# The back of a hybrid decoder block, from GLU to the output, with features instead of tokens on the partitions

## The diff under test

From GLU to the end everything is kept with features on the partitions and tokens along the free axis; x and the output are handed over in that layout (`xmT`, `out` as 128 x 16 x 1024), the host lays the weights out to match. Weights are always the stationary operand, 512 tokens the moving one.

- All weights go through one ring of five slots on POOL's queue, in the order of use. GLU: 4 blocks of two column tiles. Output projection: 8 blocks, loaded twice, once per token half (`g`). Gate and up: one block per chunk. Down: 16 blocks per part, in the first part loaded once for both halves, in the second once per half.
- The FFN is two parts of 22 chunks. `act` holds 22 chunks; a down tile sums 22 matmuls in PSUM.
- The gates are per-partition scalars in the eviction: `x1 = psum * gate + x1`. `segment` turns g1 and g2 onto the partitions like the shifts.
- The sums for the norms are made by squares on ScalarE, added on VectorE, summed over partitions by four fp32 matmuls with a column of ones (`tot`); the root's reciprocal is put on a diagonal and spread to all partitions by one fp32 matmul (`bc`). Both are units in TensorE's order. The first three gate/up chunks run their first token half ahead of the second.
- All eight PSUM banks rotate over the units, each with a `full` and a `free` semaphore.
- At the end ScalarE multiplies by the final norm's weight, VectorE and POOL by the spread root (11 and 5 tiles of 16 per half), SyncE stores 128 x 512 tiles.

```diff
+NRING = 5
+SLOT = 4096
+NHEAD = 3
+def gu_units(half):
+    fs = range(22 * half, 22 * half + 22)
+    head = [f for f in fs if f < NHEAD]
+    out = [(w, f, g) for g in range(2) for f in head for w in ("gate", "up")]
+    return out + [(w, f, g) for f in fs if f >= NHEAD for g in range(2) for w in ("gate", "up")]
+def dn_units(half):
+    if half == 0:
+        return [("dn", 0, ft, g) for ft in range(16) for g in range(2)]
+    return [("dn", 1, ft, g) for g in range(2) for ft in range(16)]
+def back_units():
+    u = glu_units() + wo_units(0) + wo_units(1) + gu_units(0) + dn_units(0) + gu_units(1) + dn_units(1)
+    u = put_after(u, ("wo", 1, 1), ("tot", 0))
+    u = put_after(u, ("wo", 4, 1), ("bc", 0))
+    u = put_after(u, ("up", 0, 0), ("tot", 1))
+    u = put_after(u, ("up", 1, 0), ("bc", 1))
+    u = put_after(u, ("dn", 1, 1, 1), ("tot", 2))
+    u = put_after(u, ("dn", 1, 3, 1), ("bc", 2))
+    return u + [("tot", 3), ("bc", 3)]
...
 def sp_program(nc, d, t, s):
-    for x, y in ((t.identf, d.ident), (t.pmask, d.pmask), (t.rnw, d.rnw), (t.bglu, d.bglu)):
+    for x, y in ((t.identf, d.ident), (t.pmask, d.pmask), (t.rnw, d.rnw), (t.bglu, d.bglu), (t.fnw, d.fnw), (t.onef, d.ones)):
...
     def segment(si):
-        dst = t.g1bc if seg == 2 else t.g2bc if seg == 5 else t.seg
+        dst = t.seg
...
-        if seg in (2, 5):
-            return
-        out = {0: t.sh1, 1: t.a1, 3: t.sh2, 4: t.a2}[seg]
+        out = {0: t.sh1, 1: t.a1, 2: t.g1, 3: t.sh2, 4: t.a2, 5: t.g2}[seg]
...
+def pool_back(nc, d, t, s):
+    for i, block in enumerate(BLOCKS):
+        if i >= NRING:
+            bank, n = WHERE[last_unit(BLOCKS[i - NRING])]
+            e.wait_ge(s.full[bank], n + 1)
+        e.dma_start(out=ring_view(t, block), in_=block_of(d, block)).then_inc(s.ring[i % NRING], 16)
...
+def pe_back(nc, d, t, s):
+        elif kind in ("gate", "up"):
+            _, f, g = unit
+            w = landed(("gu", f))
+            p, full = open_bank(unit)
+            for kc in range(16):
+                if f == 0 and kind == "gate":
+                    e.wait_ge(s.h2, 16 * g + kc + 1)
+                ins = e.matmul(p, w[:, int(kind == "up"), kc, :], t.h2[:, kc, tok(g)], start=(kc == 0), stop=(kc == 15))
+            ins.then_inc(full, 1)
+        elif kind == "dn":
+            w = landed(("dn", half, ft, g if half else 0))
+            if ft == 0 and g == 0:
+                freed_wait(e, s, gu_units(half)[-1])
+            for k in range(22):
+                ins = e.matmul(p, w[:, k, :], t.act[:, k, tok(g)], start=(k == 0), stop=(k == 21))
...
+def act_back(nc, d, t, s):
+    def shift(g):
+        for k in range(16):
+            e.activation(t.h2[:, k, tok(g)], t.tmp[i % 2][:], AF.Identity, bias=t.sh2[:, k:k + 1]).then_inc(s.h2, 1)
+    for g in range(2):
+        for k in range(16):
+            square(g, k, ("wo", k, g))
+            if g == 1 and k == 1:
+                root(0)
+            if g == 1 and k == 5:
+                shift(0)
+    root(1)
+    shift(1)
+    gates = [u for half in range(2) for u in gu_units(half) if u[0] == "gate"]
...
+def dve_back(nc, d, t, s):
+    def residual(unit, k, g, gate):
+        e.scalar_tensor_tensor(t.x1[:, k, tok(g)], p, gate[:, k:k + 1], t.x1[:, k, tok(g)], op0=ALU.mult, op1=ALU.add).then_inc(free_of(s, unit), 1)
+    def scaled(g):
+        p = full_wait(e, t, s, ("bc", g))
+        for k in range(16):
+            i = 16 * g + k
+            if i >= 2:
+                e.wait_ge(s.h2, i - 1)
+            e.scalar_tensor_tensor(t.tmp[i % 2][:], t.x1[:, k, tok(g)], t.a2[:, k:k + 1], p, op0=ALU.mult, op1=ALU.mult)
...
```

More of the change, by code:

```diff
@@ L180, in place @@
     t.yh = [t.y2[:, 0:512], t.y2[:, 512:1024]]
+    t.bank = [x[:] for x in t.p] + t.yh
     return t
@@ L268, in sp_program @@
     join(e, s.end3)
[L269 to L277, removed]
+    sp_back(nc, d, t, s)
 def pool_program(nc, d, t, s):
@@ L340, in pool_program @@
     join(e, s.end3)
[L341 to L358, removed]
+    pool_back(nc, d, t, s)
 def ada_bank(t, si, cg):
@@ L594, in pe_program @@
     join(e, s.end3)
[L595 to L616, removed]
@@ L786, in act_program @@
     join(e, s.end3)
[L787 to L803, removed]
-    join(e, s.end6)
-    for tt in range(8):
-        q = t.ssqf[:, tt:tt + 1]
-        e.activation(t.junkf[:], t.xres[:, tt, :], AF.Square, accum_out=q).then_inc(s.fsq, 1)
-        e.wait_ge(s.fms, tt + 1)
-        e.sqrt(q, q).then_inc(s.fsr, 1)
+    act_back(nc, d, t, s)
 def dve_norm(nc, t, n, tiles, src, ssq, rstd, xn, after):
@@ L1141, in dve_program @@
[L1141 to L1152 removed]
+    dve_back(nc, d, t, s)
@@ new lines, in tok, with full_wait, freed_wait, free_of @@
+def tok(g):
+    return slice(g * 512, (g + 1) * 512)
+def full_wait(e, t, s, name):
+    bank, n = WHERE[name]
+    e.wait_ge(s.full[bank], n + 1)
+    return t.bank[bank]
+def freed_wait(e, s, name):
+    bank, n = WHERE[name]
+    e.wait_ge(s.free[bank], n + 1)
+def free_of(s, name):
+    return s.free[WHERE[name][0]]
+def ring_view(t, block):
+    r = t.ring[SLOT_OF[block][0]]
+    if block[0] == "glu":
+        return r[:, 0:2048].rearrange("p (a b c) -> p a b c", a=2, b=8)
+    if block[0] == "dn":
+        return r[:, 0:2816].rearrange("p (a b) -> p a b", a=22)
+    return r[:].rearrange("p (a b c) -> p a b c", a=2, b=16)
@@ new lines, in block_of, with sp_back @@
+def block_of(d, block):
+    kind = block[0]
+    if kind == "glu":
+        return d.w_glu[block[1]]
+    if kind == "wo":
+        return d.w_out[block[1]]
+    if kind == "gu":
+        return d.w_gu[block[1]]
+    return d.w_dn[16 * block[1] + block[2]]
+def sp_back(nc, d, t, s):
+    e = nc.sync
+    for q in range(4):
+        e.dma_start(out=t.x1[:, 4 * q:4 * q + 4, :], in_=d.xmT[:, 4 * q:4 * q + 4, :]).then_inc(s.d_x1[q], 16)
+    for g in range(2):
+        for k in range(16):
+            if k in OUT_POOL:
+                e.wait_ge(s.outp, 5 * g + OUT_POOL.index(k) + 1)
+            else:
+                e.wait_ge(s.outd, 11 * g + OUT_DVE.index(k) + 1)
+            e.dma_start(out=d.out[:, k, tok(g)], in_=t.x1[:, k, tok(g)]).then_inc(s.d_out, 16)
+    e.wait_ge(s.d_out, 512)
@@ L1245 @@
         b, half = r // 2, r % 2
-        out[b, half * 1024:(half + 1) * 1024] = res.results[r]["out"]
+        out[b, half * 1024:(half + 1) * 1024] = unpack_core(res.results[r]["out"], r)
     return out
```

332 lines of the change are left out of this document (241 added, 91 removed).

## What the kernel has to compute

```python
mod = (cond @ w_ada + b_ada)[:, None, :]
sh1, sc1, g1, sh2, sc2, g2 = jnp.split(mod, 6, axis=-1)
h = rms_norm(x, norm1_w) * (1.0 + sc1) + sh1
q, k, v, g, u = split(h @ w_in)
ret_out = silu(g) * head_group_norm(retention(rotary(q), rotary(k), v))
ssm = s5_scan(u, ...)
ssm_g = gelu(ssm)
ssm_out = ssm_g * sigmoid(ssm_g @ w_glu + b_glu)
mix = concatenate([ret_out, ssm_out], axis=-1) @ w_out
x = x + g1 * mix
h = rms_norm(x, norm2_w) * (1.0 + sc2) + sh2
gate, up = split(h @ w_gate_up, 2)
x = x + g2 * ((silu(gate) * up) @ w_down)
return rms_norm(x, final_norm_w)
```

## Where the time went without the edit

| | us |
|---|---|
| two runs, median | 3192.1 (3191.09 to 3193.11) |
| profiled execution, span of its slowest core | 3207.6 |
| TensorE matmul busy in it | 2277.5 (71%) |
| VectorE busy | 1044.5 (33%) |
| ScalarE busy | 419.5 (13%) |
| POOL busy | 328.5 (10%) |
| share of the chain that ended last: TensorE, DMA, VectorE | 64%, 13%, 12% |

### Its profile

One profiled execution on the slowest core, in us unless ns is written; L12 is line 12 of the kernel. 1 busy time (PEld: TensorE's weight loads), 2 busy tenths in 40 slices (PEclk: granted clock), 3 DMA queues, 4 the chain that ended last, 5 costly groups with the idle time before them and its releaser, 6 DMA issues.

```text
span 3207.6 us, 28879 instructions; the slowest of 8 cores (3165.9 to 3207.6 us)
## 1 busy us (share of the span) xinstructions
PE 2277.5 (71%) x10376; PEld 1070.9 (33%) x10520; DVE 1044.5 (33%) x1644; ACT 419.5 (13%) x740; POOL 328.5 (10%) x486
## 2 busy tenths in 40 slices
PE   3343476575757590798886775898889888998893
PEld 1021235252525240333332332343334333343331
DVE  1111111212121108666663432223432343234415
ACT  0132201111111210111111104000000000000002
POOL 1011120111111000121221000000000000000000
PEclk7566578787878795555555886999899988998876
DMA  8988851111111110000003510441244223431323
GB/s 146 204 174 177 168 108 27 27 27 27 27 27 27 27 30 15 1 1 1 1 1 74 136 27 17 89 74 32 52 79 79 46 46 67 79 59 34 66 53 118
DMA packets 46796, 197.98 MB, mean 62 GB/s; under 512 B 6976, under 2 KB 7488, under 8 KB 38976
## 3 DMA queue, kind: packets, MB, share of 16 engines
q0 software_dynamic: 37152, 151.04, 27.4%
q1 hardware_dynamic: 9504, 45.07, 4.1%
HBM read 338.73 MB, written 8.39 MB: 108 GB/s over the span
## 4 chain that ended last, share of the span: by engine, by line
PE 64%; DMA 13%; DVE 12%; issue 5%; ACT 4%; POOL 1%; DVEq 0%; SPq 0%; ACTq 0%; POOLq 0%
PE psum L644 19%; PE psum L654 12%; DMA wada<-w_ada 7%; PE psum L548 7%; PE psum L470 6%; PE psum L456 5%; PE psum L615 4%; PE psum L522 3%; DVE wd L1134 3%; DMA wv<-w_in 2%; PE psum_y L584 2%; PE psum_y L559 1%; DVE state L901 1%; DVE wo L1107 1%; PE psum L395 1%
## 5 line engine op out<-in xcount | busy, mean ns | idle before, releaser
L644 PE MATMUL psum<-h2T,wgu 128*128 128x512 bf16 x2760 | 620.5, 385 | 11.2 <-DMA wgu<-w_gu 8.1
L654 PE MATMUL psum<-wd,act 128*128 128x512 bf16 x1379 | 394.9, 453 | 150.3 <-DVE wd L1134 146.9
L644 PEld LDWEIGHTS psum<-h2T,wgu 128*128 128x128 bf16 x2816 | 278.8, 99 | 351.1 <-issue 50.7
L1140 DVE TENSOR_TENSOR xres<-psum,xres 128x512 f32<-128x512 f32 x352 | 243.3, 691 | 204.8 <-PE psum L654 179.0
L654 PEld LDWEIGHTS psum<-wd,act 128*128 128x128 bf16 x1408 | 155.7, 113 | 389.4 <-issue 294.3
L1128 DVE TENSOR_TENSOR act<-psum,sgb 128x512 bf16<-128x512 f32 x88 | 60.9, 692 | 580.4 <-PE psum L644 580.4
L456 PE MATMUL psum<-h1T,wv 128*128 128x512 bf16 x752 | 173.3, 392 | 76.1 <-DMA wv<-w_in 75.4
L470 PE MATMUL psum<-wv,h1T 128*128 128x256 bf16 x1536 | 177.9, 281 | 67.2 <-DMA wv<-w_in 67.2
L803 ACT ACTIVATE sgb<-psum 128x512 bf16<-128x512 f32 x88 | 52.6, 597 | 1051.6 <-PE psum L644 1051.6
L470 PEld LDWEIGHTS psum<-wv,h1T 128*128 128x128 bf16 x1536 | 154.5, 101 | 90.5 <-issue 68.1
L353 POOL DMA_DIRECT2D wgu<-w_gu x88 | 46.6, 534 | 1147.9 <-PE psum L644 1017.2
(11 more groups left out here) (216 smaller groups left out, 2058.7 us busy)
## 6 DMA issues: line engine op xcount, KB each, us to landing
wada<-w_ada POOLq DMA_DIRECT2D x96, 512.0 KB, 10.4
wgu<-w_gu POOLq DMA_DIRECT2D x88, 512.0 KB, 7.1
wd<-w_dn POOLq DMA_DIRECT2D x44, 512.0 KB, 14.6
wv<-w_in POOLq DMA_DIRECT2D x16, 1024.0 KB, 11.7
xs<-xp SPq DMA_DIRECT2D x8, 1024.0 KB, 11.7
xs<-xm SPq DMA_DIRECT2D x8, 1024.0 KB, 17.4
xres<-xm SPq DMA_DIRECT2D x8, 1024.0 KB, 53.9
wo<-w_out POOLq DMA_DIRECT2D x4, 2048.0 KB, 25.4
```

The source lines that it names most:

```text
L644: ins = e.matmul(t.p[i % 6][:], t.wgu[(2 * f + j) % 4][:, kc, :], t.h2T[:, kc, g * 512:(g + 1) * 512], start=(kc == 0), stop=(kc == 15))
L654: ins = e.matmul(t.p[i % 6][:], t.act[part % 2][:, fi, tt * 128:(tt + 1) * 128], t.wd[m % 4][:, fi, :], start=(fi == 0), stop=(fi == 3))
L1140: e.tensor_tensor(t.xres[:, tt, c], t.p[(part * 48 + 16 + cg * 8 + tt) % 6][:], t.xres[:, tt, c], op=ALU.add).then_inc(s.xd, 1)
```

## On the chip

New time over old: 0.896, so faster.

The changed kernel takes **2860.4 us**, the median of two runs (2858.1 to 2862.6), for 3192.1 before: a ratio of **0.896, 95% interval 0.892 to 0.900**. The profiled run took 2862.6 us.

A forecast was written before the change was run, and what follows sets the result against it. The prediction took TensorE's matmul chain as the bound. The rebuilt part's terms summed to 1104.8 us for 1473.9, 9.6 given back, net 359.5; with core 4's slow end allowed for, 2850 us, range 2832 to 3085.

The forecast's parts named there:

- GLU: From the join to the projection: smaller weight loads, x1 beside them; 41 us (bounds 32 and 54) for 54.6.
- end: After the last down matmul: sums, root, spread, eleven products on VectorE beside five on POOL, store; 20 us for 38.3.
- join: End of stage 1, ahead of the rebuilt part: 9.6 us later, 4.6 for turning g2 and 5 for two more constants.
- projection: Output projection without multiplications by g1, gate in the eviction: 113.4 us for 158.2.
- norm stall and FFN: Second norm: TensorE idle 8.9 us plus cold restart 2.4, for 55.5; FFN without L1134: 919.1 us for 1167.3.
- What bounds the kernel: The chain through TensorE; 424 us of core 4's last 1474 are not full-speed matmuls, all the change can win.
- upper bound: GLU if all 8.4 MB of x1 on SyncE's queue go first, 20 us more: 54 us.
- fp32 pair: Norm's fp32 matmuls on TensorE, four column sums and one spread: taken 3 us, between 1.1 and 9.
- (a): Rival: clock falls to 0.81 for half the rebuilt part's matmuls, 114 us more; 2964 us, chance 0.22.
- (b): Rival: clock falls to 0.81 for all of the rebuilt part, 228 us more; 3078 us, chance 0.16.
- (c): Rival: weight ring starves TensorE in the projection and second down part, which read weights twice; 2920 us, chance 0.05.
- (d): Rival: the ring's single queue starves TensorE everywhere, under 69 GB/s on the mean; over 3192 us, chance 0.02.

## Afterwards

### Why the prediction came out as it did

The span was forecast at 2848 and is 2861.6; the time at 2850 and is 2860.4. Nearly all of the 13.6 us between the spans is in two terms that were put too low, GLU by 10.8 and the end by 4.9. The steps, on core 2, each with its forecast:

| step | forecast | measured |
|---|---|---|
| join | 9.6 later | 9.3 later (1743.0 for 1733.7, another core) |
| GLU | 41 | 51.8 |
| projection | 113.4 | 112.2 |
| norm stall and FFN | 11.3 + 919.1 | 929.7 |
| end | 20 | 24.9 |

- **What bounds the kernel: right.** The waits of TensorE and the clock behind them were the price of the weights' multiplications; taking these alone from the kernel before gave 266 us.
- **The join: one step right, one wrong, and the sum by luck.** The turn of g2 was costed at 4.6 us and takes 4.7 after the last addition of stage 1 (L804 and L806, 2.29 us each). The two more constants at the start were costed at 5 and cost 0.8: the first activation comes at 23.19 for 22.39 us. Over the eight cores stage 1 ends 11.1 us later on the mean, by 1.7 to 17.3 between one profiled execution and the other, and the ring's first issue comes 7.5 us later, by -8.7 to 16.5; that the join moved by 9.3 between core 4 and core 2 is chance. Of the 11.1, the additions for g1 are already 4.3 us late and those of the next segment 5.2, so the turn of g1 lies under its cover, as forecast; what makes the stream of w_ada some 5 us later stays open.

```profile
434.71 2.29 DVE L804 TENSOR_TENSOR tmpd<-seg_sb,identf 128x2048 f32<-128x2048 f32 x1
437.11 2.29 DVE L806 TENSOR_REDUCE g<-tmpd 128x16 f32<-128x2048 f32 x1
```

- **GLU: the step that failed.** "Taken 8 us for the first, and 8 for each block" was too low; the upper bound, where x1 goes first, was the nearer: 54 for 51.8 (its own terms, 32 and 20, give 52). The first block took 15.8 us, and the third let TensorE go on at 35.3 (1778.86 - 1743.53), where the forecast had 24. The 8 us had been put between a quarter of the old load, which itself had x beside it, and x1 first; the run without x1 beside it had its first matmul 6.4 us after the issue, close to the lower of the two. So x1 on the other queue costs the first block 9.4 us, far more than had been taken. It did not simply go first, as the bound has it: both streams together moved 239 GB/s at a DMA share of 0.97, where plain loads alone had 427, and x1's loads landed after 25.1 us (median) beside the ring's 29.6. In the kernel before x's landed after 53.9, beside a GLU load of 22.9 for the same 2 MB; why x1 leaves the ring less than x had wasn't tried.
- **Projection: right, one term too dear.** The fp32 pair was costed at 3 us for want of a row; the four column sums took 0.95 us and the spread 1.02, 2 together. No wait of the evictions shows.
- **Norm: right in mechanism and size.** The idle time was costed at 8.9 us and is 9.32, ended by ScalarE's Silu; the restart was put at 2.4 us, and the 48 matmuls behind it took 13.2 for 10.4, 2.8 more. The idle time stands behind the sixth gate/up unit, where the sum had put it:

```profile
1938.86 4.43 PE L1167 MATMUL psum<-h,ring 128*128 128x512 bf16 x10 [9.32 <-ACT sgb L1239]
```

- **FFN: right.** Two waits of 1.05 us for the last product where 0.9 was put, and no ring wait. The residual was costed at 691 ns and takes 750; it lies beside 4.75 us of matmuls per unit. In the short last part of the run with eleven parts this instruction and the sum of squares set the time.
- **End: the term for the products was mis-sized.** 7.6 us for eleven at 0.69 beside POOL's five took 12.0 beside them; without them sixteen take 9.7. The Trainium skill ("GPSIMD Engine Reference", section 1) says that POOL shares its SBUF interfaces with VectorE and that they contend where VectorE's instruction has two SBUF inputs, as a product here has; the trace agrees, 1165 ns for 685, and 7.03 us for 0.68 in the sum of squares, whose two inputs are in SBUF too.
- **The rivals.** (a) and (b) did not come: the clock was 1.00 on all eight cores. The Trainium skill ("TensorE: Matmul & The Clock Gate", Part 1) has a whole die at 13/16 under dense matmuls; the runs compared here don't show it, in an FFN that keeps TensorE busy 99% of 840 us on every core, so for these executions the measurement decides against that rule. With 0.38 on the two the chance was too high: a stretch at 1.00 on eight cores, and core 6 beside core 4, weighed more than one late stretch of two cores. The mean of 0.90 in the FFN of before went with the waits, as the run without the multiplications shows; what held core 4 at 0.81 late in that one execution stays open. (c) did not come: five buffers and even three feed the FFN. What it named, x beside a converting load, did happen, but in the GLU. (d) did not come.

### What to carry to other kernels

A multiplication of a weight block that TensorE then waits for costs more than its wait: beside 146.9 us of waits on L1134 the matmuls of L654 were busy for 394.9 us where without them it is 305.7; scaling the result during its eviction took both away. Before a load is moved out of a stage, see what the next stage loads: x1 behind the GLU won 13 us there and lost 11 in the projection; issued in quarters it kept 8 of the two stages. When parts are resized, mind the last one, where the norm's work lies beside it, and the size of each load in a ring of fixed count. Before work is shared between VectorE and POOL, time both beside each other: all of the products on VectorE alone were faster than eleven of them beside POOL.

### What the runs showed of the hardware that was not expected

- VectorE is slowed by POOL in 128x512 fp32 products: 1165 ns beside POOL, 685 alone. POOL's took 1719 there, and 1266 where VectorE had only one sum beside them; that sum stood until they were done, 7.02 to 7.03 us for 0.68 on all eight cores. POOL with VectorE idle wasn't tried.
- Beside plain loads of 2 MB, converting loads of 512 KB took 29.6 us from issue to landing (median of four), against 11.0 with the plain loads behind them.
- An fp32 matmul of 128x128 by 128x512 takes 1.02 us warm and 2.05 at the end, behind 2 us of idle time.
- 840 us of matmuls with two gaps of 1.05 us kept the granted clock at 1.00, the 2.4 GHz level, on all eight cores at once.
